# Two of the 24 weight units of a mixer stage multiplied in plain fp32 instead of in three fp32r products

## The edit

The units 0 and 2 of gate b leave the list of units that are split. ScalarE and VectorE skip them, and TensorE multiplies them with the existing `plain_job`, from the raw buffer and with the unsplit frames `S["xo"]`: 8 fp32 matmuls instead of 24 fp32r ones. As `load_unit` waits for the split of a split unit and for the job of any other, the loads that reuse their raw buffers (gb 3 and ga 1) now wait for the jobs of gb 0 and gb 2. The assignment of fp32r buffers (`weight_buffers`) skips the two units.

```diff
--- before.py
+++ after.py
@@ -87,7 +87,8 @@
 
 
 PLAIN = ("gq", "q", "pq")
-SPLITS = [u for u, (kind, _) in enumerate(UNITS) if kind not in PLAIN]
+LATE = (("gb", 0), ("gb", 2))
+SPLITS = [u for u, unit in enumerate(UNITS) if unit[0] not in PLAIN and unit not in LATE]
 RINGS = [[0, 1], [0, 1, 2]]
 
 
@@ -1283,7 +1284,8 @@
         @block.scalar
         def _(act):
             def split(u):
-                split_hi(nc, act, S, u)
+                if u in SPLITS:
+                    split_hi(nc, act, S, u)
 
             def job(j):
                 u, _ = JOBS[j]
@@ -1356,7 +1358,7 @@
             steps = S["dve_steps"]
 
             def split(u):
-                if u not in POOL_UNITS:
+                if u in SPLITS and u not in POOL_UNITS:
                     split_lo(nc, dve, S, u)
 
             def job(j):
@@ -1440,7 +1442,9 @@
             def job(j):
                 u, _ = JOBS[j]
                 kind, i = UNITS[u]
-                if kind in ("gr", "gb", "ga"):
+                if u not in SPLITS:
+                    plain_job(nc, pe, S, j, S["xo"])
+                elif kind in ("gr", "gb", "ga"):
                     own_tokens_job(nc, pe, S, j, S["xo_hi"], S["xo_lo"])
                 else:
                     name = {"wb": "ob", "wa": "oa", "wo": "mix"}[kind]
```

## What the kernel has to compute

```python
xn = rms(x, norm1_g)
dq, dk, dv, gq, gk, gv, glr, gr, ga, gb = split_cols(xn @ w_in)
o_a = diff_attention(dq, dk, dv)
o_b = rms(gla(gq, gk, gv, glr), gla_norm_g) * silu(gr)
mix = sigmoid(ga) * (o_a @ w_branch_a) + sigmoid(gb) * (o_b @ w_branch_b)
h = x + mix @ w_out
y = h + peer(rms(h, norm2_g))
```

## Where the time went without the edit

| | |
|---|---|
| time, median of 3 | 619.7 us (619.47 to 653.89) |
| the profiled execution: its time, its span | 618.6 us, 616.8 us |
| spans of the 8 cores | 610.3 to 616.8 us |
| busy share: TensorE, VectorE, ScalarE, GpSimd | 84%, 58%, 41%, 22% |
| TensorE busy, 244 to 256 us | 11.81 of 12 us, granted clock 1.00 |
| 256 to 264 us | 0.63 of 8 us, granted clock 0.73 |
| 264 to 280 us | 13.93 of 16 us, granted clock 0.82 |
| 280 to 306 us | 26.00 of 26 us, granted clock 1.00 |
| 306 to 354 us | 41.16 of 48 us, granted clock 0.96 |
| load of a unit, issue to landing, 235 to 312 us | 5.9 / 7.0 / 12.9 us (min / median / max) |

### Its profile

The page is one execution under the profiler, slowest core; times in us unless marked ns, Lnnn a source line. Parts: engine busy times, 40 slices in busy tenths (PEclk is TensorE's granted clock), DMA queues, the critical chain, the costliest instruction groups (busy, mean ns, idle before and its releaser), DMA issues. The chain is left out here.

```text
span 616.8 us, 8323 instructions; the slowest of 8 cores (610.3 to 616.8 us)
## 1 busy us (share of the span) xinstructions
PE 515.6 (84%) x3074; PEld 369.7 (60%) x3074; DVE 356.8 (58%) x757; ACT 250.4 (41%) x501; POOL 138.5 (22%) x131
## 2 busy tenths in 40 slices
PE   0999999999999998579988778998886866666765
PEld 0999999888999867568888645453232312121211
DVE  2944498253563305487766543858585767768443
ACT  2624648253441214476893536523231313133111
POOL 1701101611100000600024303242433423233320
PEclk9999999999999999989998975799998999999899
DMA  8930555452942243975587795999999999999994
GB/s 212 318 132 18 172 171 168 119 146 100 251 147 40 74 126 100 310 259 209 173 284 244 267 286 191 337 323 341 338 343 344 317 340 345 341 340 343 326 342 149
DMA packets 24460, 144.68 MB, mean 235 GB/s; under 512 B 4476, under 2 KB 5292, under 8 KB 8164
## 3 DMA queue, kind: packets, MB, share of 16 engines
q0 software_dynamic: 11440, 78.31, 37.9%
q1 hardware_dynamic: 12404, 64.27, 33.3%
q10 hardware_dynamic: 576, 1.58, 0.7%
HBM read 140.60 MB, written 1.44 MB: 230 GB/s over the span
## 5 line engine op out<-in xcount | busy, mean ns | idle before, releaser
L1852 PE MATMUL bank<-d_uv,d_act 128*72 128x512 f32 x288 | 139.5, 614 | 44.5 <-ACT d_act L1659 44.5
L1783 DVE SCALAR_TENSOR_TENSOR d_uv<-d_uv,d_xl 128x1024 f32<-128x1024 f32 x72 | 88.0, 1222 | 77.0 <-DMA d_uv<-in_uv,d_expert 77.0
L241 DVE TENSOR_TENSOR w_lo<-all_w_all_raw,w_hi 128x1024 fp32r<-128x1024 f32 x70 | 88.3, 1306 | 62.3 <-ACT w_hi L231 62.2
L1597 POOL DMA_INDIRECT d_uv<-in_uv,d_expert x72 | 76.1, 1057 | 172.7 <-PE bank L1852 107.0
L1852 PEld LDWEIGHTS bank<-d_uv,d_act 128*72 128x72 f32 x288 | 37.4, 145 | 129.1 <-ACT d_act L1659 81.5
L231 ACT ACTIVATE w_hi<-all_w_all_raw 128x1024 fp32r<-128x1024 f32 x76 | 75.9, 1050 | 21.7 <-DMA all_w_all_raw<-in_w_all 13.2
L272 PE MATMUL bank<-w_hi,gla_x_hi 128*128 128x256 f32 x256 | 73.6, 287 | 0.0
L1649 ACT ACTIVATE d_gelu<-d_dot 128x1 f32<-128x1 f32 x72 | 14.6, 203 | 144.7 <-DVE d_uv L1783 144.4
L274 PE MATMUL bank<-w_hi,gla_x_lo 128*128 128x256 f32 x256 | 72.4, 283 | 0.0
L273 PE MATMUL bank<-w_lo,gla_x_hi 128*128 128x256 f32 x256 | 72.4, 283 | 0.0
L272 PE MATMUL bank<-gla_x_hi,w_hi 128*128 128x256 f32 x192 | 57.0, 297 | 14.6 <-DVE gla_x_lo L767 14.6
(11 more groups left out here) (300 smaller groups left out, 885.0 us busy)
## 6 DMA issues: line engine op xcount, KB each, us to landing
all_w_all_raw<-in_w_all SPq DMA_DIRECT2D x46, 1024.0 KB, 7.3
d_w_raw_d<-in_w_all SPq DMA_DIRECT2D x5, 1024.0 KB, 15.0
all_scratch<-mix_kT SPq DMA_DIRECT2D x32, 64.0 KB, 2.0
all_scratch<-k_scales POOLq DMA_DIRECT2D x16, 128.0 KB, 10.9
a_const_a<-in_const_a SPq DMA_DIRECT2D x1, 1369.5 KB, 21.0
d_uv<-in_uv,d_expert POOLq DMA_INDIRECT x72, 13.3
mix_kT<-in_xT ACTq DMA_DIRECT2D x2, 512.0 KB, 14.9
mix_kT<-in_xT SPq DMA_DIRECT2D x2, 512.0 KB, 12.4
```

The source lines that it names most:

```text
L241: engine.tensor_tensor(S["w_lo"][slot][:, c], S["w_raw"][buf][:, c], S["w_hi"][slot][:, c].bitcast(F32), ALU.subtract).then_inc(S[RESTS_AT ...
L1597: pool.indirect_dma_start(out=W["uv"][:, e % SLOTS, :], out_offset=None, in_=A["uv"], in_offset=bass.IndirectOffsetOnAxis(ap=W["expert"][: ...
L1783: nc.vector.scalar_tensor_tensor(out=W["uv"][:, e % SLOTS, 0:D], in0=W["uv"][:, e % SLOTS, 0:D], scalar=1.0, in1=W["xl"][:, g, :], op0=ALU ...
L1852: ins = nc.tensor.matmul(y_bank[rows, f, :], at, W["uv"][:, e % SLOTS, D + f * 512:D + (f + 1) * 512], start=e == 0, stop=e == items - 1)
```

## Timing with the edit

New time over old: 0.9979, so close to no change.

| | before | after |
|---|---|---|
| median of all timed runs | 620.27 us | 618.68 us |
| ratio of times, 95% interval | | 0.9979, 0.9969 to 0.9989 |
| profiled execution: time, span | 618.6, 616.8 us | 619.79, 618.0 us |
| spans of the 8 cores, mean | 613.7 us | 613.6 us |

The ratio is worth 1.3 us (0.0021 of 620): faster by an amount that can be measured, half of the 2.5 us that were forecast. The single profiled execution after was one of the slower ones of its kernel; its cores are read by stages here, not by their spans.

What follows compares the result with a forecast made beforehand. TensorE takes mixer units in order, held by the next unit's weights. Terms -1.3 - 2.7 + 1.2 + 0.8 = -2.0 us, with a little more clock -2.5, gave 617.2 us, between 613.8 and 620.8.

Steps and rivals of the forecast that it cites:

- the first unit's half: Gate b's first unit, multiplied plain from its landing at 259.5: of 3.9 us wait only about 1.3 should stay gained.
- the half clock: Matmuls 0.21 us apart, not 0.12, behind TensorE's idle; counted only as savings: some 0.7 us, then a little more.
- the sum: Whole kernel: -1.3 - 2.7 + 1.2 + 0.8 = -2.0 us, before a little more clock made it -2.5 us.
- the 0.5 us: The "little more clock" that took the summed gain from -2.0 to -2.5 us, carried into the expert stage.
- the third unit's split: Gate b's third unit: 2.36 us on VectorE at 268.19, before gated output and score maxima; removal saves 2.7 us.
- the idle before the turns: TensorE's 2.07 us wait before the attention's turns mostly goes without the third unit's split: about 2 us gained.
- the clock behind it: Half clock on TensorE after the wait before the attention's turns: some 0.7 us gained when that wait goes.
- the late load: Gate a's second unit lands near 285, not before its split at 283.74, as its buffer frees later: costs about 0.8 us.
- the plain product costs more on TensorE: A plain job takes 3.47 us, a split job 2.87: about 1.2 us more for the two jobs.
- the loss that the forecast feared from it: Late load holds both in-order split engines and the stall spreads through attention: about 622 us; slower by over 2%: chance 0.02.

Runs made afterwards that it cites:

- its second run: The changed kernel executed again unaltered, on one chip with the own-raw-buffer and third-unit-alone kernels; ratio 0.9982 to the kernel before.

## Review

### Why the prediction was wrong

The main cause: the change is worth 1.3 us (ratio 0.9979) because its two halves work against each other. The third unit of gate b without its split, alone, makes the kernel 3.3 us faster (0.9947). Adding the first unit, multiplied plain from its landing, costs 2.2 us again, give or take about 1.7: the whole change measured 0.9982 on the same chip. The forecast had the direction, and a size of 2.5 us; it had the first unit's half wrong.

**The step that failed: the first unit was to bring 1.3 us less 0.6 us for its longer product, and the half clock was to cost nothing anywhere.** The unit started at its landing, as said (idle before it 2.48 us and not 7.43 on core 0), but what follows it, the attention's first score products, is released by the softmax step behind the second unit's load and split. The early start moved the scores forward by 0.85 us (22.51 us from the stage's first product to the scores, 23.36 with the third unit alone), about as much as the spread between cores. TensorE stood idle for 2.7 to 5.1 us before the scores could start. Behind that idle it ran the scores and the start of the second unit's product at half clock: on core 0 the granted clock from 266 to 273 us was 0.54 (1.2 GHz for most of it), and 1.00 with the third unit alone. From the scores to the first turn (the product that transposes and combines the softmax weights) the same instructions took 6.88 us on average instead of 4.77 (with the third unit alone, seven of eight cores ran them at full clock), so 2.1 us were paid for 0.85 us. In the kernel before, the half clock fell into the first unit's own product, and TensorE waited for ScalarE before the turns anyway (0.8 to 2.3 us on the eight cores). The forecast named the half clock only as something that the change would save, 0.7 us and another 0.5 us on top of the sum; the 0.5 us had no source, and the first unit's half went the other way.

That the clock makes these instructions longer, and not the order of the work, shows inside one execution of the changed kernel: a core at granted clock 1.00 took 4.65 us from the scores to the first turn, one at 0.50 took 6.63 us, by the same program. Of the 16 cores in two executions of the change 15 ran that stretch partly at half clock. The Trainium skill, "TensorE: Matmul & The Clock Gate", section "What's actually happening", states that idle TensorE drops to 1.2 GHz and that where it changes back differs from run to run; the traces agree, with 0.21 us between matmuls behind the idle and 0.12 us elsewhere, and with cores of one execution that differ.

**Right at its place: the third unit's split.** It stood in front of the gated output and the score maxima. About 2 us were forecast for the idle before the turns, and 0.7 us for the clock behind it, 2.7 in all. Without the split alone, scores to first turn fell from 6.61 to 4.77 us, so by 1.8 us; the idle was 1.6 us on the mean of the cores, where the forecast had read 2.07 on the slowest. The stretch behind it fell by 0.37 us (10.40 to 10.03) although it holds a plain product that takes 0.6 us more, so by 1.0 us like for like: half the cores had run it at half clock. That makes 2.8 us. The whole half was forecast at 1.3 us (2.7 less 0.6 for the product and 0.8 for the late load), and the kernel gained 3.3 us, between 2.0 and 4.6; its trace reached the expert stage only 1.6 us sooner than the trace before. What made the gain in time larger stays open.

**Right: the plain product costs more on TensorE.** 3.47 us against 2.87 us in the kernel before. From the first pair's turns to the second pair's, a stretch without idle that holds the third unit's product, TensorE took 11.06 us with the change and 10.45 before on the cores at full clock: 0.6 us, as forecast. What TensorE saves or loses there is carried to the end: with 2 of the 8 slices of that product the stretch was 2.6 us shorter and the kernel was faster than the change by 3.8 us, give or take 2.

**Right in mechanism, too small: the late load.** The second unit of gate a was to land near 285 us, behind its present split at 283.74, and to give back 0.8 us. It came at 286.12 on core 0 (ScalarE waited 4.93 us), and VectorE took the next score maxima 2.6 us after their scores were ready. With the third unit in a raw buffer of its own, which removes this wait, the sigmoids came 0.9 us and the expert stage 1.3 us earlier, and the kernel was 2.0 us faster than the change, give or take 1.5. So it cost 1.3 us by the trace and 2.0 us by the time. It did not spread into the loss that the forecast feared from it (a kernel of 622 us). The kernel before with late loads and nothing else measured 1.0024 with an interval of 0.9 % either way, which says nothing on its size.

**The sum.** Forecast were 0.7 us of gain for the first unit, 1.3 for the third and 0.5 for the clock. The first unit lost 2.2 us and the third gained 3.3; that the total came out with the right sign, and within 1.2 us, is errors that offset each other and not the mechanism. The loss of 2.2 us is the difference between two measured kernels, and only part of it is traced: 2.1 less 0.85 us up to the first turn. The other 0.9 us lie behind the first values (0.6 up to the sigmoids, 0.3 from there to the expert stage), their cause is not shown, and two executions of the same changed kernel differ by more (108.1 and 109.6 us to the expert stage). What the first unit alone is worth stays open (0.4 to 5.4 us faster by its time, 0.7 us at the first turn by the trace): there the third unit's split still holds up the first turn, and scores to first turn grew by only 0.8 us. Open too is some 0.7 us between the sigmoids and the expert stage that nearly every variant lost against the one execution of the kernel before (45.8 us against 46.5 to 46.9), within the spread of that stretch between cores (0.9 us).

### What to carry to other kernels

Starting a product earlier is worth only what its successor can use. If the successor waits for something else, the early finish makes a hole right in front of it, and behind such holes of 1.9 to 5.1 us TensorE ran the critical work at half clock on 15 of 16 cores here; ask where the idle moves to, and not only how much of it goes. A product straight from a landing buffer also holds that buffer until its end, and on engines whose queues are walked in order the late load behind it holds up unrelated work (4.93 us of waiting here, 1.3 to 2.0 us of the kernel): price both before the split is dropped, unit by unit, and keep the units where a split stood in front of other work.

### What the runs showed of the hardware that was not expected

- Half clock came behind idles of 1.92 and 2.67 us (core 0 of the change, and core 5 of its second run), while idles of 1.81 us (core 5 of the change) and 2.70 us (core 0 with the own raw buffer) left the clock at 1.00: in these traces the length of the last idle does not decide it alone.
- What half clock cost in one such stretch varied: with no idle before the turns, scores to first turn took 4.65 to 4.67 us at full clock, 5.2 and 5.6 us on two cores where only the scores ran at half clock, and 6.1 to 7.6 us where it lasted into the second unit's product, so 1.5 to 2.9 us.
